# Sparse attention: two key/value tiles in halves of the tokens first, the token-major values third

**Profiler page.** The page is one execution under the profiler, slowest core; times in us unless marked ns, Lnnn a source line. Parts: engine busy times, 40 slices in busy tenths (PEclk is TensorE's granted clock), DMA queues, the critical chain, the costliest instruction groups (busy, mean ns, idle before and its releaser), DMA issues.

```text
span 2819.7 us, 32073 instructions
## 1 busy us (share of the span) xinstructions
PE 2726.5 (97%) x13040; PEld 2201.4 (78%) x13040; DVE 1444.1 (51%) x2164; ACT 1035.6 (37%) x1598; POOL 202.6 (7%) x180
## 2 busy tenths in 40 slices
PE   7999899999999999999999999989999989999998
PEld 5887788888776667888888888878877768888887
DVE  6687577764455554655444544244334344544432
ACT  3676422222356563323333223222234432332321
POOL 0000100000004341000020000000001000100000
PEclk9999999999999999999999999999999979999999
DMA  7433255564310001232332333322222213223231
GB/s 279 135 120 105 75 177 174 173 209 126 101 53 16 23 8 60 83 104 91 103 92 90 98 97 97 98 80 92 98 75 90 68 38 98 90 90 104 89 103 56
DMA packets 78691, 278.87 MB, mean 99 GB/s; under 512 B 8576, under 2 KB 10944, under 8 KB 78160
## 3 DMA queue, kind: packets, MB, share of 16 engines
q1 hardware_dynamic: 78544, 276.82, 30.4%
HBM read 274.69 MB, written 2.10 MB: 98 GB/s over the span
## 4 chain that ended last, share of the span: by engine, by line
PE 92%; DVE 4%; ACT 3%; issue 1%; DMA 1%; SPq 1%; DVEq 0%; ACTq 0%
PE bank L545 26%; PE bank L546 25%; PE bank L547 25%; PE bank L946 3%; PE bank L613 1%; PE bank L615 1%; PE bank L614 1%; PE bank L927 1%; PE bank L909 1%; DVE w_lo L1621 1%; PE bank L953 1%; PE bank L488 1%; PE bank L751 1%; DMA raw<-in_hg_v 1%; PE bank L862 0%
## 5 line engine op out<-in xcount | busy, mean ns | idle before, releaser
L545 PE MATMUL bank<-h_hi,w_hi 128*128 128x512 f32 (+1 forms) x2224 | 869.0, 391 | 13.8 <-DVE h_lo L1723 6.8
L547 PE MATMUL bank<-h_hi,w_lo 128*128 128x512 f32 (+1 forms) x2224 | 860.4, 387 | 0.0
L546 PE MATMUL bank<-h_lo,w_hi 128*128 128x512 f32 (+1 forms) x2224 | 860.3, 387 | 0.0
L1621 DVE TENSOR_TENSOR w_lo<-raw,w_hi 128x1024 fp32r<-128x1024 f32 (+2 forms) x430 | 523.6, 1232 | 493.7 <-ACT w_hi L1092 493.5
L1092 ACT ACTIVATE w_hi<-raw 128x1024 fp32r<-128x1024 f32 (+2 forms) x430 | 434.9, 1032 | 408.8 <-PE bank L547 351.2
L545 PEld LDWEIGHTS bank<-h_hi,w_hi 128*128 128x128 f32 x2224 | 420.4, 189 | 102.4 <-DVE h_lo L1723 9.6
L547 PEld LDWEIGHTS bank<-h_hi,w_lo 128*128 128x128 f32 x2224 | 420.0, 189 | 85.6
L546 PEld LDWEIGHTS bank<-h_lo,w_hi 128*128 128x128 f32 x2224 | 420.5, 189 | 83.1 <-issue 0.7
L545 PE MATMUL bank<-mid_hi,w_hi 128*128 128x512 f32 (+1 forms) x770 | 290.3, 377 | 0.0
L546 PE MATMUL bank<-mid_lo,w_hi 128*128 128x512 f32 (+1 forms) x770 | 289.4, 376 | 0.0
L547 PE MATMUL bank<-mid_hi,w_lo 128*128 128x512 f32 (+1 forms) x770 | 289.4, 376 | 0.0
(11 more groups left out here) (341 smaller groups left out, 3042.1 us busy)
## 6 DMA issues: line engine op xcount, KB each, us to landing
raw<-in_up SPq DMA_DIRECT2D x88, 512.0 KB, 3.6
raw<-in_bup SPq DMA_DIRECT2D x88, 512.0 KB, 3.5
raw<-in_ada SPq DMA_DIRECT2D x80, 512.0 KB, 4.4
raw<-in_down SPq DMA_DIRECT2D x32, 512.0 KB, 3.8
raw<-in_bdown SPq DMA_DIRECT2D x32, 512.0 KB, 3.6
raw<-in_b_conv SPq DMA_DIRECT2D x24, 512.0 KB, 3.4
staged<-in_ada SPq DMA_DIRECT2D x16, 512.0 KB, 13.6
raw<-in_down SPq DMA_DIRECT2D x16, 384.0 KB, 3.4
```

Source lines behind the costliest of these rows:

```text
L545: e.matmul(out[:, tokens], hi[:, ws], x_hi, start=first and i == 0, stop=False)
L546: e.matmul(out[:, tokens], hi[:, ws], x_lo, start=False, stop=False)
L547: m = e.matmul(out[:, tokens], lo[:, ws], x_hi, start=False, stop=last and i == nk - 1)
L1621: e.tensor_tensor(w_lo[q % SPLIT_SLOTS][:, 0:n], source[:, 0:n], hi.bitcast(F32), ALU.subtract).then_inc(weights_lo.up(q), 1)
```

**Timings so far.**

| | before |
|---|---|
| time, median of 3 runs | 2820.86 us (2819.99 to 2821.61) |
| profiled execution: its time | 2821.42 us |
| profiled execution: its span | 2819.7 us |
| TensorE matmul busy | 2726.5 us (97%) |
| VectorE busy | 1444.1 us (51%) |
| ScalarE busy | 1035.6 us (37%) |
| GpSimd busy | 202.6 us (7%) |
| mean granted TensorE clock | 0.983 |
| share of TensorE in the chain of waits | 92% |

**Reference program.**

```python
def nsa_mixer(h, w_in, w_out, cmp_pe, cmp_w1, cmp_w2):
    ...
    split_at = [D_MODEL + j * kvd for j in range(7)]
    q, k_c, v_c, k_s, v_s, k_w, v_w, gate = jnp.split(h @ w_in, split_at, axis=-1)
    gate = jax.nn.sigmoid(gate.astype(jnp.float32)).reshape(B, S, G, HPG, 3)
    ...
    kc = compress(k_c, cmp_pe[0], cmp_w1[0], cmp_w2[0])
    vc = compress(v_c, cmp_pe[1], cmp_w1[1], cmp_w2[1])
    ...
# ahead of it: h = rmsnorm(x, norm_mix) * (1 + scale) + shift
```

**Patch.** The stream of weights, and the three compute engines with it, take tiles 0 and 1 of `nsa_kv` as a pair ahead of `nsa_v`, then the gate, then the other tiles. The gate's transposes move behind tile 2. VectorE waits for ScalarE's copies ahead of its own second copy of a tile, where it waited behind it. The number of products is the same.

```diff
--- before.py
+++ after.py
@@ -157,8 +157,8 @@
     plan += mix(values[4:], ada[0][16:22]) + mix(heads, ada[0][22:40]) + fm("hg_out", range(8))
     ffn0 = up("up0") + down("down0")
     plan += mix(ffn0[:-8], ada[0][40:] + ada[1]) + ffn0[-8:]
-    plan += tm("nsa_v", range(1)) + [("w", "nsa_gate", (0,), 8 * 48)]
-    plan += fm("nsa_kv", (0, 1, 2, 3, 4, 6, 5, 7)) + fm("nsa_q", range(8))
+    plan += fm("nsa_kv", (0, 1)) + tm("nsa_v", range(1)) + [("w", "nsa_gate", (0,), 8 * 48)]
+    plan += fm("nsa_kv", (2, 3, 4, 6, 5, 7)) + fm("nsa_q", range(8))
     plan += fm("nsa_out", range(8))
     plan += up("up1") + down("down1")
     plan += up("bup1") + down("bdown1")
@@ -824,6 +824,7 @@
             ffn(0)
 
 
+            products(2, [("nsa_kv", 0), ("nsa_kv", 1)])
             token_products(2, "nsa_v", 0)
             q, = take(("nsa_gate", (0,)))
             hi, lo = w_hi[q % SPLIT_SLOTS], w_lo[q % SPLIT_SLOTS]
@@ -836,14 +837,13 @@
                 m = e.matmul(out, lo[:, ws], h_hi[:, k, :], start=False, stop=k == KT - 1)
             m.then_inc(filled.up("nsa_gate", 0), 1)
             filled.also("unit", q)
-            products(2, [("nsa_kv", 0)])
+            products(2, [("nsa_kv", 2)])
             out = open_bank(S, "gate_t")
             w.wait_ge(*nsa_act("gate_rows"))
             for tok in range(4):
                 m = e.transpose(out[:, 48 * tok:48 * tok + 48], pc_t[0:48, tok * P:(tok + 1) * P], ident[0:48, 0:48])
             m.then_inc(filled.up("gate_t"), 1)
-            for i in (1, 2, 3):
-                products(2, [("nsa_kv", i)])
+            products(2, [("nsa_kv", 3)])
 
             out = open_bank(S, "pe")
             w.wait_ge(cmp_landed, 32)
@@ -1342,19 +1342,21 @@
             ffn(0)
 
 
-            for kp in range(4):
+            take(2)
+            finish_norm(2)
+
+            def values_and_gate():
+                for kp in range(4):
+                    take()
+                for tok in range(4):
+                    src = bank("nsa_v", 0, tok).rearrange("p (g d) -> p g d", d=HD)
+                    w.wait_ge(*filled("nsa_v", 0, tok))
+                    e.activation(v_tm[:, tok, :, :], src, ACT.Copy).then_inc(nsa_act.up("v", tok), 1)
+                    emptied["nsa_v", 0, tok] = nsa_act("v", tok)
                 take()
-                if rest[0] is not None:
-                    finish_norm(1)
-            for tok in range(4):
-                src = bank("nsa_v", 0, tok).rearrange("p (g d) -> p g d", d=HD)
-                w.wait_ge(*filled("nsa_v", 0, tok))
-                e.activation(v_tm[:, tok, :, :], src, ACT.Copy).then_inc(nsa_act.up("v", tok), 1)
-                emptied["nsa_v", 0, tok] = nsa_act("v", tok)
-            take()
-            w.wait_ge(*filled("nsa_gate", 0))
-            e.activation(pc_t[0:48, :], bank("nsa_gate", 0)[0:48, :], ACT.Sigmoid).then_inc(nsa_act.up("gate_rows"), 1)
-            emptied["nsa_gate", 0] = nsa_act("gate_rows")
+                w.wait_ge(*filled("nsa_gate", 0))
+                e.activation(pc_t[0:48, :], bank("nsa_gate", 0)[0:48, :], ACT.Sigmoid).then_inc(nsa_act.up("gate_rows"), 1)
+                emptied["nsa_gate", 0] = nsa_act("gate_rows")
 
             def stack_keys(tile):
                 keys, br = k2[tile % 2], (tile - 4) // 2
@@ -1365,7 +1367,10 @@
                         e.activation(keys[64 * half:64 * half + 64, par, br, 0, :], src, ACT.Copy).then_inc(nsa_act.up("keys", tile, par), 1)
 
             for i in (0, 1, 2, 3, 4, 6, 5, 7):
-                take()
+                if i == 2:
+                    values_and_gate()
+                if i >= 2:
+                    take()
                 if i >= 4:
                     stack_keys(i)
                 else:
@@ -1374,7 +1379,7 @@
                     for half in range(2):
                         to = kv_c[64 * half:64 * half + 64, i // 2, 2 * (i % 2), 0:T - 16 * half]
                         e.activation(to, src[:, 16 * half:T], ACT.Copy).then_inc(nsa_act.up("kv_c", i), 1)
-                if i == 0:
+                if i == 2:
                     w.wait_ge(*filled("gate_t"))
                     e.activation(gate[:, :, :].rearrange("p a b -> p (a b)"), bank("gate_t")[:, 0:192], ACT.Copy).then_inc(nsa_act.up("gate"), 1)
                     emptied["gate_t",] = nsa_act("gate")
@@ -2040,12 +2045,9 @@
             ffn(0)
 
 
-            for kp in range(4):
-                take()
-                if rest[0] is not None:
-                    finish_norm(1)
-                fold()
-            take()
+            take(2)
+            finish_norm(2)
+            fold()
 
             def stack_keys(tile):
                 keys, br = k2[tile % 2], (tile - 4) // 2
@@ -2059,7 +2061,11 @@
                 emptied["nsa_kv", tile] = nsa_vec("keys", tile)
 
             for i in (0, 1, 2, 3, 4, 6, 5, 7):
-                take()
+                if i == 2:
+                    for _ in range(5):
+                        take()
+                if i >= 2:
+                    take()
                 if i >= 4:
                     stack_keys(i)
                 else:
@@ -2067,10 +2073,11 @@
                     src = bank("nsa_kv", i)[64:P, :]
                     for half in range(2):
                         to = kv_c[64 * half:64 * half + 64, i // 2, 2 * (i % 2) + 1, 0:T - 16 * half]
+                        if half:
+                            w.wait_ge(*nsa_act("kv_c", i))
                         e.tensor_copy(to, src[:, 16 * half:T]).then_inc(nsa_vec.up("kv_c", i), 1)
-                    w.wait_ge(*nsa_act("kv_c", i))
                     emptied["nsa_kv", i] = nsa_vec("kv_c", i)
-                if i == 0:
+                if i == 2:
                     g0 = gate[:, 0, :].rearrange("p (h b) -> p h b", b=3)[:, :, 0:1]
                     w.wait_ge(*nsa_act("gate"))
                     w.wait_ge(*nsa_pool("valid"))
@@ -2450,7 +2457,7 @@
             load_to(6)
             for i in range(2):
                 e.dma_start(x[:, 4 * i:4 * i + 4, :], dram["x"][:, 4 * i:4 * i + 4, :]).then_inc(x_landed[i], 16)
-            load_to(units[first_of["nsa_v"]] + 4)
+            load_to(units[first_of["nsa_kv"]] + 4)
             w.wait_ge(*filled("down0", KT - 1, 1))
             e.dma_start(cw1[:, :, :, :], dram["cmp_w1"]).then_inc(cmp_landed, 16)
             e.dma_start(cw2[:, :, :], dram["cmp_w2"]).then_inc(cmp_landed, 16)
```

**Predicted.** TensorE was taken to bound the kernel, waiting only at norm boundaries. Removing 9.4 - 4.1 = 5.3 us, less 3.1 new idle and 1.7 low clock, gave 0.5 us faster: 2820.3 us, range 2818.0 to 2822.0.

**After the run.** Change in run time: +0.15%.

| | before | after |
|---|---|---|
| time, median of 22 runs | 2820.53 us | 2824.98 us |
| lowest | 2818.99 us | 2822.02 us |
| profiled execution: its time | 2821.42 us | 2822.83 us |
| profiled execution: its span | 2819.7 us | 2821.0 us |
| mean granted clock in it | 0.983 | 0.985 |

The ratio is 1.0015, 95% interval 1.0009 to 1.0022: about 4.2 us slower (2.5 to 6.2). The forecast was 0.5 us faster. Eleven of the 22 executions of the new kernel took 2825 us and more, up to 2830.21. One of the 22 executions of the kernel before took 5476.86 us, which moves its median by under 0.1 us; no other execution of it in this study took more than 2823.01. The profiled execution of the new kernel is one of its quick ones.

A forecast was written before the change was run, and what follows sets the result against it.

The forecast's parts named there:

- the sum: Forecast total at this boundary: 5.3 gained, less 3.1 new idle, less 1.7 low clock, 0.5 us faster.
- the wait of 3.79 us: TensorE's wait for the second half of the tokens, after the values' first 12 matmuls; part of 9.4 us lost.
- a new bank wait of about 3.1 us: Values need all four banks while two tiles' copies queue: 1.2 + 1.2 + 0.7, about 3.1 us of idle TensorE.
- the cost of the pair: Two feature-major tiles in halves, read at the next boundary: 14.99 us against 10.9 in full tokens, losing about 4.1.
- 9.4: Time lost in the old values at this boundary: 31.23 us taken where 96 matmuls need 21.8.
- 10.9: Time in us for the pair's work in full tokens, 96 x 0.227 / 2.
- The low clock behind the new idle: Slower matmuls after the new wait, counted at 1.7 us; without it the time is 2818.6.
- The strongest way to the other side: Low clock through the values' first 6 us, costing 1.3 us more: 2821.7 us; slower by over 0.2% has chance 0.04.

**Why the prediction was wrong.**

It forecast 2820.3 us, 0.5 faster than before; measured were 2824.98, some 4.2 slower and outside its range of 2818.0 to 2822.0. Below, the pair is the two key/value tiles that now come first, the values are the token-major product behind them, and the stage is all from the first product of the mixer to the first matmul of the key compression.

The main cause of the slower time is the idle of 3.12 us between the pair and the values. The token-major values open all four PSUM banks of the ring ahead of their first matmul, and two of them still hold the two key/value tiles that have just ended. With the pair accumulated in two other banks and nothing else changed, the kernel took 2819.24 us instead of 2824.30 beside it (before: 2821.41), and the stage became 3.3 us shorter. The idle was in the sum, though. What the sum had wrong is how little would be gained against it.

Point by point:

- That the change takes away the wait of 3.79 us and the low clock around it was right. Before, the first 31.2 us of the stage held 21.8 us of work.
- That a new bank wait of about 3.1 us appears was right: 3.12 in every trace of the new kernel (3.11 in one). VectorE's wait for ScalarE's copies, which the change moved ahead of its own second copy, is 0.53 us of idle within it; what this move alone costs was not run.
- The step that failed is the cost of the pair. The prediction read 14.99 us for two tiles in halves at the next norm boundary and carried it over. Here the pair takes 17.16. That alone takes the forecast from 2820.3 to 2822.5, out of its range. VectorE's h halves set the pair's pace, and between them it splits two weight units here and one there. With one split taken out, the pair and the bank wait together shrank by 1.65 us (20.44 to 18.79), and by 1.66 with the pair in other banks. The boundary that served as the measure also had a low clock of its own (0.72 from 1124 to 1130), and its only wait inside the pair was 0.60 us, so VectorE's pace was not plain to see there. The other 0.5 us were not isolated; GpSimd works beside VectorE early here and not there, and two of VectorE's operations within the pair take 0.83 and 0.60 us instead of 0.48, which was only read.
- With this the stage gives 9.4 - (17.2 - 10.9) = 3.1 us and takes 3.3, the idle with the step around it: 0.2 us slower and not 2.2 faster, before any low clock. Three traces show just this, 59.43 to 59.45 us against 59.25 in the trace that the prediction used.
- The 9.4 us lost before were read from one execution. In a second traced execution of the same kernel the values took 30.15 us instead of 31.23, so 8.4 were lost; the gain can be 1.1 us smaller for that reason alone.
- The low clock behind the new idle, counted at 1.7 us as a certainty, comes in three of six traced executions and costs 1.4 to 1.6 there. It was named and its size was about right.
- What the sum had no term for is the low clock further down. In the execution of 2827.66 us the clock also fell where the attention heads begin, 88 us behind the bank wait; from the compression to the end that execution took 2044.45 us, the five others 2040.03 to 2040.50. The prediction held that TensorE waits for nothing between two norm boundaries, and this was a misreading. The trace of before has 11.5 us of waits between 745 and 1120 (line and what it waited for, us in total, times, longest):

```profile
PE bank L909 <- DVE nsa_maxes L2112: 9.7, 15, 1.0
PE bank L909 <- DVE nsa_q L2098: 1.4, 1, 1.4
PE bank L927 <- POOL nsa_probs L2415: 0.4, 1, 0.4
```

  The new kernel has the wait of the second line too, and behind it the clock fell in the execution of 2827.66 us.

- The strongest way to the other side that the prediction named, a longer low clock in the values, ended at 2821.7. It did not happen in this form: behind the bank wait no trace has slow matmuls for more than some 3.4 us. And it was too small, since it kept the 14.99 us and knew no low clock at the heads.

The Trainium skill says in "TensorE: Matmul & The Clock Gate", Part 1, that the number of slow matmuls at the start of a kernel varies from run to run, because the chip's own timing of the clock gate is not tied to the kernel. The traces show such a variation deep inside the kernel too: of six executions with the same instructions three have the low clock behind the bank wait, and one of these has it at the heads as well. The three with neither took 2822.6 to 2822.8 us, the others 2824.04, 2825.62 and 2827.66.

Open are two things. The average over the traced executions, six after and two before, gives +1.5 us in the stage (60.20 against 58.71), +0.7 behind it, -0.4 ahead of it and +0.7 at the first matmul: +2.4 together, at the low end of the measured interval. The six traced ones after average 2824.2 us, 0.8 under the median of 2824.98, and the two before 2821.7, 1.2 above theirs; eight of the 22 executions of the new kernel took over 2826 us, and only one of that kind has a trace. So the rest of the 4.2 us is not traced. And the first matmul started at 12.73 to 13.14 us in six traces of the new kernel, at 11.80 and 12.60 in two of the old one and at 11.54 to 12.55 in three edited ones, which begin with the same loads. It hangs on one wait for a load of the first weights, 0.23 us in the first trace of the old kernel and 1.53 in the first of the new. Whether the change moves this or chance did is not settled. Nor is it known why the clock falls at the heads in some executions. It did so in one of six traces of the new kernel and in the one trace with other banks and one split less, and in neither of the two of the old kernel, too few to say that the change brings it. The run with other banks alone has a slower group of four in eleven that may be the same, but no trace of one.

**What to carry to other kernels.**

When a product that ends in several accumulators at once moves ahead of one that opens the whole ring, count the copies between them as idle time. Here other banks took it away, and the median fell by 5.1 us where the wait and the step around it were 3.3; that the rest is the low clock which the idle brings in some executions fits the traces but was not shown. Another order was not tried. When the cost of a form is read from another place in the same kernel, compare what the helper engines do between its steps there: one weight split more made it 1.65 us dearer. For a change of a few microseconds, read more than one trace of each kernel: the first pair here showed 0.2 us in the stage, and two traces of the old kernel differed there by 1.1.

**What the runs showed of the hardware.**

The same instructions gave 2822 to 2830 us. A low clock behind the bank wait cost 1.4 to 1.6 us where 2.7 to 3.4 us of matmuls ran at it. In the trace of 2825.62 us it was also low early in the pair (granted clock 0.83 from 720 to 730, against 1.00 in the first trace), and the pair was no longer for it, 742.71 - 722.27 = 20.44 us to the first value matmul as at the full clock, since TensorE waited for VectorE there anyway.

A low clock can fall in one execution and not in the next at the same wait: behind an idle of 3.12 us in three of six traces of the new kernel and in the one trace with one split less, behind one of 1.40 us in one of the six and in the one trace with other banks and one split less. The two traces of before have it around the wait of 3.79 us, at different moments, and their stage took 59.25 and 58.16 us.
